# The experts' down weights issued from ScalarE's queue instead of SyncE's

**Trace summary.** One profiled execution on the slowest core, in us unless ns is written; L12 is line 12 of the kernel. 1 busy time (PEld: TensorE's weight loads), 2 busy tenths in 40 slices (PEclk: granted clock), 3 DMA queues, 4 the chain that ended last, 5 costly groups with the idle time before them and its releaser, 6 DMA issues.

```text
span 999.8 us, 14160 instructions
## 1 busy us (share of the span) xinstructions
PE 914.5 (91%) x5649; PEld 605.8 (61%) x5661; DVE 414.0 (41%) x889; ACT 275.9 (28%) x455; POOL 297.9 (30%) x251
## 2 busy tenths in 40 slices
PE   3899999999999999999989999999998989888985
PEld 1589999987999988997633434434433334333431
DVE  3401167436642257578853333323332232222327
ACT  1563544344576488351420000000000000000110
POOL 7255655450434353750101111111111111111204
PEclk9999999999999999999999999999999999999998
DMA  9977055456767754496798999999999999999992
GB/s 351 269 189 151 4 123 130 85 132 216 231 175 245 168 195 138 138 343 252 274 422 331 428 423 426 426 423 425 427 424 427 425 427 425 426 426 425 426 362 94
DMA packets 58491, 295.63 MB, mean 296 GB/s; under 512 B 7593, under 2 KB 9265, under 8 KB 44554
## 3 DMA queue, kind: packets, MB, share of 16 engines
q1 hardware_dynamic: 47512, 277.41, 75.1%
q10 hardware_dynamic: 4914, 9.28, 2.6%
q0 software_dynamic: 6016, 8.26, 2.4%
HBM read 291.55 MB, written 14.70 MB: 306 GB/s over the span
## 4 chain that ended last, share of the span: by engine, by line
PE 55%; DMA 30%; DVE 8%; ACT 3%; issue 3%; SPq 0%; ACTq 0%; POOLq 0%
DMA ring<-in_w_exp_up 19%; PE bank L1575 15%; PE bank L1181 7%; PE bank L1598 7%; PE bank L1183 6%; PE bank L1182 6%; DMA ring<-in_w_in 5%; DMA ring<-in_w_cond 2%; DMA expert_inputs<-hf 1%; DMA ring<-in_w_branch_a 1%; PE bank L1565 1%; DVE hf L2147 1%; PE bank L1587 1%; ACT hf L1026 1%; PE bank L1114 1%
## 5 line engine op out<-in xcount | busy, mean ns | idle before, releaser
L1575 PE MATMUL bank<-ring,hf 128*64 128x512 f32 x992 | 222.2, 600 | 14.8 <-DMA ring<-in_w_exp_up 14.7
L624 POOL TENSOR_TENSOR w_lo<-ring,w_hi 128x1024 fp32r<-128x1024 f32 x72 | 177.3, 2472 | 183.8 <-ACT w_hi L834 183.7
L1181 PE MATMUL bank<-h_hi,w_hi 128*128 128x320 f32 x568 | 179.9, 317 | 3.4 <-ACT vb L783 1.9
L1183 PE MATMUL bank<-h_hi,w_lo 128*128 128x320 f32 x568 | 175.5, 309 | 0.0
L1575 PEld LDWEIGHTS bank<-ring,hf 128*64 128x64 f32 x992 | 78.7, 138 | 155.4 <-issue 155.4
L1026 ACT ACTIVATE hf<-bank 64x512 f32<-64x512 f32 x31 | 18.2, 588 | 429.2 <-PE bank L1575 429.2
L1598 PE MATMUL bank<-ring,he 128*64 128x512 f32 x512 | 130.8, 658 | 0.6 <-DVE he L2151 0.5
L1182 PE MATMUL bank<-h_lo,w_hi 128*128 128x320 f32 x376 | 116.1, 309 | 0.0
L1181 PEld LDWEIGHTS bank<-h_hi,w_hi 128*128 128x128 f32 x568 | 106.7, 188 | 8.7 <-ACT vb L783 2.3
L1183 PEld LDWEIGHTS bank<-h_hi,w_lo 128*128 128x128 f32 x568 | 106.6, 188 | 0.0
L2147 DVE TENSOR_TENSOR hf<-hf,bank 64x512 f32<-64x512 f32 x31 | 21.4, 690 | 200.3 <-ACT hf L1026 200.3
(11 more groups left out here) (423 smaller groups left out, 1274.8 us busy)
## 6 DMA issues: line engine op xcount, KB each, us to landing
ring<-in_w_exp_down SPq DMA_DIRECT2D x32, 2048.0 KB, 30.4
ring<-in_w_exp_gate SPq DMA_DIRECT2D x31, 2048.0 KB, 28.1
ring<-in_w_exp_up SPq DMA_DIRECT2D x31, 2048.0 KB, 32.1
ring<-in_w_in SPq DMA_DIRECT2D x14, 2048.0 KB, 13.8
cond_slot<-in_w_cond SPq DMA_DIRECT2D x8, 2048.0 KB, 8.1
ring<-in_w_cond SPq DMA_DIRECT2D x3, 2048.0 KB, 17.3
extra<-in_w_in SPq DMA_DIRECT2D x2, 2048.0 KB, 22.3
ring<-in_w_branch_b SPq DMA_DIRECT2D x2, 2048.0 KB, 10.9
```

Source lines behind the costliest of these rows:

```text
L624: pool.tensor_tensor(w_lo_of[slot][:, :, c], raw[:, :, c], w_hi[:, :, c].bitcast(F32), ALU.subtract)\
L1181: mm(b, hi[:, k, c], x_hi[:, k, :], start=(k == 0), stop=False)
L1183: last = mm(b, lo[:, k, c], x_hi[:, k, :], start=False, stop=(k == KT - 1))
L1575: last = mm(bank[1][64 * q:64 * q + 64, :], xg[:, k % 4, k // 4, :], ring[s + q][:, k * FF:k * FF + FF], start=(k == 0), stop=(k == KT - 1 ...
```

**Old kernel.**

| quantity | value |
|---|---|
| time, median of 3 runs | 1001.35 us (1000.62 to 1003.12) |
| time of the profiled execution | 1001.57 us |
| its span in the profile | 999.8 us |
| TensorE, matmuls busy | 914.5 us (91%) |
| ScalarE busy | 275.9 us (28%) |
| mean granted TensorE clock | 0.977 of full speed |
| memory read / written | 291.55 MB / 14.70 MB |
| DMA queue q1 (hardware), moved | 277.41 MB |
| DMA queue q10 (hardware), moved | 9.28 MB |
| down weights, issue to landing, median | 30.4 us |
| gate weights, issue to landing, median | 28.1 us |
| up weights, issue to landing, median | 32.1 us |

**Computes.**

```python
for e in range(N_EXPERTS):                       # 32 experts, D_MODEL 1024, EXPERT_FF 512, f32
    he = jax.nn.silu(tok @ p['w_exp_gate'][e]) * (tok @ p['w_exp_up'][e])
    y = y + combine[:, e:e + 1] * (he @ p['w_exp_down'][e])
```

**Change tried.** ScalarE issues the down weights of experts 3 to 31, each right behind its gate activation of the expert two before (`silu(e)` and then the weights of expert e + 2). It waits for the down product of expert e - 1, which has used that slot before. SyncE issues gate and up alone.

```diff
             for e in range(3, 6):
-                for q in range(2 if e == 3 else 0, 3):
+                for q in range(2 if e == 3 else 0, 2):
                     sp.wait_ge(S[USED[q]], e - 2)
                     expert_chunk(e, q, base(e) + q)
             with sp.Fori(0, E // 3 - 2) as it:
                 for r in range(3):
-                    for q in range(3):
+                    for q in range(2):
                         sp.wait_ge(S[USED[q]], it * 3 + (r + 4))
                         expert_chunk(it * 3 + (6 + r), q, base(r) + q)
             for e in (30, 31):
-                for q in range(3):
+                for q in range(2):
                     sp.wait_ge(S[USED[q]], e - 2)
                     expert_chunk(e, q, base(e) + q)
...
             act.wait_ge(S["hf_out"], 48)
+
+            def down_weights(e, slot, used):
+
+                act.wait_ge(S["down_ps"], used)
+                act.dma_start(ring[slot][:, :], a["w_exp_down"][0][bass.ds(e, 1)].rearrange("e (p f) n -> p (e f n)", f=FT))\
+                    .then_inc(chunk_in[slot], 16)
+
             for e in range(1, 3):
                 silu(e)
+                down_weights(e + 2, base(e + 2) + 2, e)
             with act.Fori(0, (E - 7) // 3) as it:
                 for r in range(3, 6):
                     silu(it * 3 + r)
+                    down_weights(it * 3 + (r + 2), base(r + 2) + 2, it * 3 + r)
             for e in range(3 + (E - 7) // 3 * 3, E - 1):
                 silu(e)
+                if e + 2 < E:
+                    down_weights(e + 2, base(e + 2) + 2, e)
                 if e + 2 in slot_rows:
```

**Outcome.** Change in run time: +1.2%.

The change made the kernel slower: 1016.23 us (median of 4 runs, 1013.06 to 1016.73) against 1001.33 us of the kernel before in the same comparison. The ratio of the two kernels, estimated over their runs, is 1.0124, with a 95% interval of 1.0102 to 1.0145; the two medians alone would give 1.0149. The profiled execution after took 1013.06 us with a span of 1011.3 us, 11.5 us more than before.

What follows compares the result with a forecast made beforehand. The prediction took the expert stage to be bound by the weight stream at 425 GB/s, not by TensorE. It summed 1001.35 + 4.93 + 4.93 = 1011.2 us and forecast 1011 us, between 1005 and 1016.

Steps and rivals of the forecast that it cites:

- second term: End of the expert stage: down chunks run ahead, last gate and up chunks end the stream, delaying the last product 4.93 us.
- The stage is bound by the weight stream, so a second queue can move nothing faster: Expert stage from 540 us: DMA engines always busy at 425 GB/s, 14.8 us per expert, no idle time to fill.
- The first down chunk is issued behind the next activation; one chunk's time, 4.93 us, is lost for good: Expert 3's down chunk, issued at 530.21 us before, moves beside the gate chunk of 537.07 us; 4.93 us never made up.
- The last gate and up chunks end the stream, another 4.93 us: Stream's end: with two queues down chunks run ahead, so the last product starts 4.93 us later than with one queue.
- the forecast's 9.9: Expert stage: the two forecast losses together, 4.93 us for the late first chunk and 4.93 us at the stream's end.

**Why the prediction was right in its direction and wrong in its second term.**

The main cause of the slowdown is that down weights on a queue of their own run ahead of the gate and up weights, while one set of saturated DMA engines serves both queues, and that this goes on until the last expert. Two down chunks get ahead of each expert's up chunk, and in the runs that issue them early on ScalarE's queue this costs 9.5 to 9.7 us, the time of two chunks. It is shown by use of the second queue in parts: with ScalarE issuing the down chunks of experts 3 to 19 and SyncE the other 12 in the old order the kernel took 1.0004 times the time before (0.9985 to 1.0022); with ScalarE issuing only the last 12 it took 1.0100 times (1.0081 to 1.0120). In the profile of the latter the delay rises by 8.8 us in one step behind the first down chunks on ScalarE's queue and then stays, which a cost for each chunk would not do. The late issue of the first chunk adds to it: with all chunks in one queue, but issued as late as in the change, the kernel took 1.0052 times the time before (1.0029 to 1.0075).

- **"The stage is bound by the weight stream, so a second queue can move nothing faster": right.** In the stretch from 880 to 940 us the engines moved 425 GB/s before and after. But TensorE feels the bound late: before, it first waited for an up chunk at expert 18 (763.46 us), after the change at expert 11 (667.28 us), as it lives on the weights loaded ahead until then. This is why the changed kernel is level with the one before, within 0.2 us, for nine of the first ten experts. Issuing from ScalarE takes 0.34 us and lies in its idle time (12.71 us before the next activation, at 549.43 us).
- **"The first down chunk is issued behind the next activation; one chunk's time, 4.93 us, is lost for good": right.** The window from 520 to 550 us moved 2.02 MB less, 4.75 us at 425 GB/s, and the run that issues late from one queue lost 5.2 us (interval 2.9 to 7.5). In its profile the stretch from 530 to 540 us moved 9 GB/s.
- **"The last gate and up chunks end the stream, another 4.93 us": this is the step that failed.** That down chunks run ahead was right; that it counts only in the last chunk was not. They land 14.3 us after issue instead of 35.7, so in the saturated stretch every expert's gate and up chunks are late by the down bytes that went first: two chunks and not one. With the down chunks issued early on ScalarE's queue and nothing late, the kernel fell 9.7 us behind from expert 2 to expert 23 and was still 9.0 behind at expert 31, where this term was forecast at 4.93. Giving only the last down chunk back to SyncE brought the ratio from 1.0124 to 1.0102, with overlapping intervals, and in the profile 1.6 us and not 4.93, since the last experts then stood 13.24 us apart with no wait for weights: TensorE was the limit there, and could not catch up in two or three experts what had been lost before.
- **The sum.** 1011 us was forecast, with 1016 as the upper end; the median was 1016.23 us, and 1.0124 times the time before is 1013.7. In the profiled execution the experts cost 9.7 us more, close to the forecast's 9.9, but by a delay of 12.3 us at expert 18 of which the last experts gave back 2.6. That the two agree is in part luck: at expert 31, counted from expert 2, the second queue alone (issued early) cost 9.0 us and the late issue alone 3.6, 12.6 together, and the change 9.6.
- **A third term was missing: the final stage, +2.93 us in the profiled execution.** There VectorE adds up the scattered rows of one block of 128 tokens and GpSimd those of another. VectorE's two sums start 0.8 us behind the start of the last down product in both kernels; what changed is that GpSimd's now run at the same time. The loads of the scattered rows are issued once the last scatter has landed, at 972.15 us instead of 959.37, and land sooner (7.3 us instead of 16.6, median), so GpSimd starts 0.48 us after the down product instead of 6.11. VectorE's sums then take 3.38 and 3.25 us instead of 1.22 and 1.23, and TensorE waits 2.86 us for them. Before, VectorE and GpSimd in the final stage:

```profile
974.13 1.22 DVE L2218 TENSOR_TENSOR ring<-ring 128x1024 f32<-128x1024 f32 x1
975.39 1.23 DVE L2220 TENSOR_TENSOR ring<-ring,x 128x1024 f32<-128x1024 f32 x1
...
979.45 2.98 POOL L721 TENSOR_TENSOR ring<-ring 128x1024 f32<-128x1024 f32 x1 [27.83 <-DMA ring<-expert_rows]
```

The changed kernel, with TensorE's wait:

```profile
972.15 1.53 SPq L539 DMA_DIRECT2D ring<-expert_rows  x3
...
982.38 2.62 POOL L721 TENSOR_TENSOR ring<-ring 128x1024 f32<-128x1024 f32 x1 [19.97 <-DMA ring<-expert_rows]
982.70 3.38 DVE L2229 TENSOR_TENSOR ring<-ring 128x1024 f32<-128x1024 f32 x1
985.08 3.20 POOL L723 TENSOR_TENSOR ring<-ring,x 128x1024 f32<-128x1024 f32 x1
...
986.11 3.25 DVE L2231 TENSOR_TENSOR ring<-ring,x 128x1024 f32<-128x1024 f32 x1
...
989.42 1.98 PE L1681 MATMUL bank<-ring,ident 128*128 128x512 f32 x4 [2.86 <-DVE ring L2231]
```

No run moved the loads of the scattered rows by themselves, but the traces of all runs agree. With the last down chunk given back to SyncE the sums coincide again (3.38 and 3.25 us, TensorE waits 2.85), with the early issue added one of them does (3.38 and 1.22, wait 1.66). In the other four experiments they do not: VectorE's sums take 1.21 to 1.23 us and TensorE does not wait for them. With all down chunks early on ScalarE's queue the stretch from expert 31's activation to the end took 29.07 us, as before (29.04). Whether the sums coincided in the runs of the change that were not profiled is not known, and neither is where their further 3 us lie.

The terms do not add exactly: up to expert 23, counted from expert 2, the late issue alone cost 4.4 us in its profile and the second queue alone 9.7, together 14.1, against 11.4 of the change, which swings from expert to expert. The give-back in the last experts, where TensorE is the limit, takes some more; how much is its share was not measured.

**What to carry to other kernels.**

When the DMA engines are saturated, as here at 425 GB/s with one queue and with two, a second queue does not add bandwidth; it changes who is served first. One queue in the order in which data is wanted is then a schedule, and a transfer put on a queue of its own is lifted out of that schedule: ask what it will overtake. A delay from overtaking is a debt that can be paid back if the old order returns early enough (at expert 20 of 32 all 9.8 us came back within five experts), whereas a request issued late, with the engines idle meanwhile, is lost. And where TensorE lives on weights loaded ahead, look for the expert at which it first waits for them: an earlier loss shows only there.

**What the runs showed of the hardware that was not expected.**

- A down chunk alone on its queue did not take half of the engines: 2.097 MB landed in 14.3 us, 147 GB/s, about a third of the 425 GB/s, while SyncE's queue had a backlog throughout. An equal split would have given 9.9 us; the 14.3 us also hold the time from the issue to the first byte, which no run here parts from the rest. The Trainium skill (DMA: Bandwidth & Descriptors, "Queues, rings and completion order") says that each DMA engine goes round robin between the queues with work, packet by packet; the runs show the interleaving, but not an equal split by bytes.
- VectorE's additions of 128 x 1024 elements took 3.38 and 3.25 us while GpSimd added beside them, against 1.22 and 1.23 us before, when GpSimd started only at 979.45 us. GpSimd's two took 2.62 and 3.20 us, against 2.35 and 2.34 with VectorE out of the way (with the down chunks issued early on ScalarE's queue). The same 3.38 us came in all three profiled runs in which the two coincided, and 1.21 to 1.23 us in the five in which they did not. The Trainium skill (SBUF — State Buffer, "Who interferes with whom") says that a VectorE operation with two inputs in SBUF contends with a GpSimd one that reads SBUF, one blocking the other; these numbers agree. No run was made for it alone.
